# Residual stored to memory during the expert layers, 96 block slots, and expert blocks woven into the gate stretches

## What was changed

- The residual `x_res` shares its memory with slots 80 to 95 of `w_blk`, and `big`, `wbuf`, `scr` and the scores of tiles 0 and 1 share theirs with other slots, so that there are 96 slots. When an expert layer starts, `x_res` (2 MB) is stored to the output tensor; while the last v blocks run it is loaded back. The expert rows of tiles 0 and 1 are kept in `h_row` until then.
- With the slots, 24 blocks of u are woven into the first gate stretch (three in four rounds) and 32 of v into the second (one a round). Between the stretches are 32 pairs and 8 blocks of u.
- VectorE's gather steps in the gate stretches go from 21 each to 36 and 40; those placed elsewhere are changed to fit.
- Of tile 0 the first four heads are numbered one by one (`first_head`), and the gathers of a head start when it is numbered; 14 u steps run among them.
- ScalarE's gelu and exp calls are put at other places, two or three gelu calls into each gate stretch.

```diff
...
@@ -55,20 +55,25 @@
 LAG, WAIT = 32, 4
 GROUPS_16 = STEPS // TOPK
 HALF = NKEY // 2
-SLOTS = 70
+SLOTS = 96
 SPARE = SLOTS - HALF
+X_SLOT = SLOTS - 16
+SC_SLOT = HALF
+U_GATES = 24
 PAIRS = NKEY // 2
 BATCH = 8
 SUBS = DTOK // BATCH
 CHUNK_ORDER = [(0, 0), (0, 1), (2, 1), (2, 0), (3, 1), (3, 0), (1, 0), (1, 1)]
 LATER_ROWS = list(range(8, 16)) + list(range(8))
-FIRST_V = list(range(16, HALF)) + list(range(SPARE, 16)) + list(range(SPARE))
-U_SLOTS = list(range(16, HALF)) + list(range(16)) + list(range(HALF, SLOTS)) + FIRST_V[:NKEY - SLOTS]
+FIRST_V = list(range(SPARE, HALF)) + list(range(16, SPARE)) + list(range(16))
+U_SLOTS = (list(range(16, HALF)) + list(range(16)) + list(range(X_SLOT, SLOTS)) + list(range(SC_SLOT, SC_SLOT + 8)) +
+           list(range(SPARE, HALF)) + list(range(SC_SLOT + 8, X_SLOT)))
 U_BLOCKS = U_SLOTS[:HALF] + [s + HALF - SPARE for s in U_SLOTS[HALF:]]
-V_SLOTS = FIRST_V + list(range(32, SLOTS)) + list(range(SPARE, 32))
+V_SLOTS = FIRST_V + list(range(X_SLOT, SLOTS)) + list(range(SPARE, X_SLOT))
 V_BLOCKS = V_SLOTS[:HALF] + [s + HALF - SPARE for s in V_SLOTS[HALF:]]
 SCORE_PAIRS = (24, 28)
-EARLY_GELUS, LATE_GELUS = {5: 0, 13: 1, 21: 2, 31: 3}, {38: 5, 44: 6, 50: 7, 56: 8, 62: 9}
+EARLY_GELUS, LATE_GELUS = {10: 1, 24: 2, 31: 3}, {47: 6, 52: 7, 56: 8, 59: 9}
+GATE_GELUS = ({14: 4, 29: 5}, {3: 10, 15: 11, 28: 12})
...
@@ -158,7 +163,7 @@
         psum = ctx.enter_context(nc.psum_tensor("psum", [P, 8, 512], F32))
-        x_res = sb("x_res", [P, LAT, D])
+        w_blk = sb("w_blk", [P, SLOTS, DTOK])
         mod_row = sb("mod_row", [P, 6 * D])
         ident = sb("ident", [P, P])
         ones = sb("ones", [P, P])
@@ -168,6 +173,15 @@
         ssq = sb("ssq", [P, 8])
         rms = sb("rms", [P, 8])
         rinv = sb("rinv", [P, 8])
+
+
+        def flat(ap):
+            return ap.rearrange("p a b -> p (a b)")
+
+        big = flat(w_blk[:, 0:32, :])
+        wbuf = flat(w_blk[:, 32:64, :]).rearrange("p (b n) -> p b n", b=2)
+        scr = flat(w_blk[:, SC_SLOT:SC_SLOT + 16, :])
+        x_res = flat(w_blk[:, X_SLOT:SLOTS, :]).rearrange("p (t d) -> p t d", t=LAT)
...
@@ -271,8 +282,7 @@
             def tmp2(name, shape, dt=F32):
                 return scope.enter_context(nc.sbuf_tensor(name, shape, dt))
-            w_blk = tmp2("w_blk", [P, SLOTS, DTOK])
-            v_ring = tmp2("v_ring", [P, RING + 2, D])
+            v_ring = tmp2("v_ring", [P, RING, D])
             u_blk = tmp2("u_blk", [P, DRING, D])
             v_blk = tmp2("v_blk", [P, DRING, D])
             h_row = tmp2("h_row", [P, GT, D])
@@ -284,12 +294,9 @@
             tab = tmp2("tab", [P, DT, 3, SEL])
             tab_t = tmp2("tab_t", [P, 3, DTOK])
             top_i = tmp2("top_i", [P, CROWS, TOPK], U32)
-            best = tmp2("best", [P, CHEADS, TOPK])
             pos = tmp2("pos", [P, CHEADS, TOPK], U32)
...
-            soft = tmp2("soft", [P, CHEADS, TOPK])
-            soft_e = tmp2("soft_e", [P, CHEADS, TOPK])
             soft_s = tmp2("soft_s", [P, 2, CHEADS])
             gate = tmp2("gate", [P, GT, SEL])
...
         part_f, ids_f = (o1_odd[:, 4 + 2 * b:6 + 2 * b, :] for b in range(2))
+        best, soft, soft_e = (o1_even[:, b, :].rearrange("p (h k) -> p h k", h=CHEADS) for b in range(3))
         u_buf = [mod_row[:, j * D:(j + 1) * D] for j in range(RING)]
         v_buf = [v_ring[:, j, :] for j in range(RING)]
-        dump = v_ring[:, RING, :]
...
+        dump = flat(o2[:, 1, :, :])
         h_tok23 = flat(w_blk[:, 0:8, :]).rearrange("p (t d) -> p t d", t=DT)
         h_q = w_blk[:, 8:16, :]
         keys = flat(w_blk[:, 16:24, :])
         q_t = w_blk[:, 24:26, :]
-        scores01 = flat(v_ring[:, RING - 2:RING + 2, :]).rearrange("p (t s) -> p t s", t=GT)
+        scores01 = flat(w_blk[:, SC_SLOT:SC_SLOT + 16, :]).rearrange("p (t s) -> p t s", t=GT)
...
@@ -426,20 +431,27 @@
                 sp.dma_start(keys, a["keys"][layer]).then_inc(in_keys, 16)
                 for i in range(DRING):
                     u_load(layer, i)
+                sp.wait_ge(h_ready, TT + LAT + 2 * LAT * layer)
+                sp.dma_start(out.rearrange("(t p) d -> p t d", p=P), x_res[:, :, :]).then_inc(x_out, 16)
                 for m in (2, 3, 0, 1):
                     weights(m % 2, a["q_w"][layer, m], 4096)
                 for i in range(DRING, HALF):
                     u_load(layer, i)
                 for i in range(DRING):
                     v_load(layer, i)
-                for i in range(HALF, SLOTS):
+                for i in range(HALF, HALF + U_GATES + DRING):
                     u_load(layer, i)
-                for i in range(SLOTS, NKEY):
+                for j in range(SPARE):
+                    v_load(layer, j + DRING)
+                    u_load(layer, HALF + U_GATES + DRING + j)
+                for i in range(HALF + U_GATES + DRING + SPARE, NKEY):
                     u_load(layer, i)
-                    if i - SLOTS + 1 >= DRING:
-                        v_load(layer, i - SLOTS + 1)
-                for i in range(NKEY - SLOTS + 1, NKEY):
+                for i in range(SPARE + DRING, NKEY):
                     v_load(layer, i)
+                    if i == HALF + 16 + DRING:
+                        sp.wait_ge(vb_done, layer * NKEY + HALF + 16)
+                        sp.wait_ge(x_out, (layer + 1) * 16)
+                        sp.dma_start(x_res[:, :, :], out.rearrange("(t p) d -> p t d", p=P)).then_inc(x_in, 16)
...
                         k = layer * STEPS + i
-                        if i % CSEL == 0:
+                        if i % CSEL == 0 or i < CSEL and i % TOPK == 0:
                             pool.wait_ge(idx_ready, n.take(idx_ready))
                         if i >= RING:
                             pool.wait_ge(u_done, k - RING + 1)
@@ -535,8 +548,6 @@
                     if i >= LAG:
                         s = i - LAG
                         k = layer * STEPS + s
-                        if s == 3:
-                            pool.wait_ge(idx_ready, 4 * layer + 2)
...
@@ -777,6 +788,11 @@
                         act.wait_ge(tab_ready, 2 * layer + 1)
                     if p == SCORE_PAIRS[1]:
                         act.wait_ge(tab_ready, 2 * layer + 2)
+                    if p == HALF // 2:
+                        act.wait_ge(x_out, (layer + 1) * 16)
+                        act.wait_ge(idx_ready, 7 * layer + 5)
+                    if p == PAIRS - 4:
+                        act.wait_ge(idx_ready, 7 * layer + 7)
...
@@ -812,14 +828,14 @@
                     if s == 4:
                         exps()
                     if s == 14:
-                        exps()
+                        gelus(0)
                     q_copy(s)
...
                 for p in range(HALF // 2):
                     evict_pair(p)
-                    if p in (4, 11, 18, 26):
+                    if p in (1, 6, 13, 21, 27):
                         exps()
                     if p in EARLY_GELUS:
                         gelus(EARLY_GELUS[p])
@@ -829,21 +845,21 @@
                 act.wait_ge(tab_ev, n.own(tab_ev))
                 for i in range(SUBS):
                     one_hots(0, i)
-                    if i % 8 == 5 and i // 8 < SPARE // 2:
-                        evict_pair(HALF // 2 + i // 8)
-                    if i == 24:
-                        gelus(4)
-                for p in range(SLOTS // 2, PAIRS):
+                    if i % 8 in (2, 5, 7):
+                        evict_pair(HALF // 2 + 3 * (i // 8) + (2, 5, 7).index(i % 8))
+                    if i in GATE_GELUS[0]:
+                        gelus(GATE_GELUS[0][i])
+                for p in range((HALF + U_GATES) // 2, PAIRS):
                     evict_pair(p)
-                    if p in (42, 48):
+                    if p in (50, 55):
                         exps()
                     if p in LATE_GELUS:
                         gelus(LATE_GELUS[p])
                 for i in range(SUBS):
                     one_hots(1, i)
-                    if i == 12:
-                        gelus(10)
-                for g in range(11, GROUPS_16):
+                    if i in GATE_GELUS[1]:
+                        gelus(GATE_GELUS[1][i])
+                for g in range(13, GROUPS_16):
                     gelus(g)
...
@@ -1179,15 +1195,16 @@
                         tables(0)
                 tables(1)
                 for i in range(SUBS):
-                    if i % 4 == 0 and i // 4 < SPARE:
-                        u_block(HALF + i // 4)
+                    if i % 4 < 3:
+                        u_block(HALF + 3 * (i // 4) + i % 4)
                     gates(0, i)
-                for j in range(NKEY - SLOTS):
+                for j in range(SPARE):
                     v_block(j)
-                    u_block(SLOTS + j)
+                    u_block(HALF + U_GATES + j)
+                for i in range(HALF + U_GATES + SPARE, NKEY):
+                    u_block(i)
                 for i in range(SUBS):
```

(75 more changed lines are left out.)

## The program it belongs to

```python
def peer(x, q_w, keys, u, v):              # 16,384 experts, u and v: [16384, 1024]
    q = (xb @ q_w).reshape(-1, 8, 2, 128)
    s = einsum('thkc,hknc->thkn', q, keys)             # 8 heads x 2 x 128 scores for each token
    s1, i1 = top_k(s[:, :, 0], 16); s2, i2 = top_k(s[:, :, 1], 16)
    cand = s1[..., :, None] + s2[..., None, :]         # 256 candidates for each head
    top, pos = top_k(cand, 16)
    idx = take(i1 * 128 + i2, pos)                     # 16 experts for each head, 128 for each token
    g = softmax(top)
    a = gelu(einsum('td,thkd->thk', xb, u[idx]))
    return einsum('thk,thkd->td', g * a, v[idx])
# each layer: x = x + m[2] * mixer(...); x = x + m[5] * peer(modulate(x, ...), ...)
```

## Where the time went without the edit

| | us |
|---|---|
| time before, median of 3 runs (3768.09 to 3771.15) | 3768.73 |
| profiled execution, time | 3769.41 |
| profiled execution, span | 3767.6 |
| busy: PE, DVE, POOL, ACT | 3360.5, 2729.0, 1454.0, 944.5 |
| L1169 gate products on PE, busy, 4 gate stretches | 383.7 |
| L1656 and L1253, one u step and one v step on DVE | 1.225, 1.288 |

### Profiler output for the unedited kernel

One profiled execution on the slowest core, in us unless ns is written; L12 is line 12 of the kernel. 1 busy time (PEld: TensorE's weight loads), 2 busy tenths in 40 slices (PEclk: granted clock), 3 DMA queues, 4 the chain that ended last, 5 costly groups with the idle time before them and its releaser, 6 DMA issues. The chain is left out here.

```text
span 3767.6 us, 36935 instructions
## 1 busy us (share of the span) xinstructions
PE 3360.5 (89%) x12618; PEld 2289.0 (61%) x12618; DVE 2729.0 (72%) x5033; ACT 944.5 (25%) x2060; POOL 1454.0 (39%) x1341
## 2 busy tenths in 40 slices
PE   7999999889999889999988884999978999988991
PEld 4555555545888776666673331788877666666440
DVE  5788787732899879956386666599978966468667
ACT  2233343311211382000480002221156010075000
POOL 0233233200134434456136662023443447425775
PEclk7999999989999868999868996999976999976995
DMA  5222333223479958999559994269975999856997
GB/s 206 90 95 95 103 112 111 95 89 117 145 260 351 355 177 301 375 376 409 197 182 375 409 405 144 95 207 334 331 295 187 385 355 405 347 160 236 409 409 279
DMA packets 245036, 942.96 MB, mean 250 GB/s; under 512 B 28017, under 2 KB 28145, under 8 KB 239601
## 3 DMA queue, kind: packets, MB, share of 16 engines
q0 software_dynamic: 147456, 536.94, 38.9%
q1 hardware_dynamic: 95376, 381.65, 27.0%
q10 hardware_dynamic: 2016, 22.02, 1.6%
HBM read 938.40 MB, written 2.10 MB: 250 GB/s over the span
## 5 line engine op out<-in xcount | busy, mean ns | idle before, releaser
L533 POOL DMA_INDIRECT mod_row<-in_u,ids x512 | 641.1, 1252 | 1466.5 <-DVE dots L1656 1012.9
L1152 PE MATMUL psum<-v_blk,w_blk 128*128 128x512 f32 x2048 | 947.7, 614 | 35.7 <-DMA v_blk<-in_v 31.7
L875 PE MATMUL psum<-h_d,u_blk 128*128 128x256 f32 x4096 | 939.0, 387 | 29.2 <-DMA u_blk<-in_ut 20.2
L875 PEld LDWEIGHTS psum<-h_d,u_blk 128*128 128x128 f32 x4096 | 793.4, 195 | 201.1 <-issue 64.1
L1253 DVE SCALAR_TENSOR_TENSOR y_acc<-v_ring,wts,y_acc 128x1024 f32<-128x1024 f32 x508 | 654.1, 1288 | 179.5 <-DMA v_ring<-in_v,ids 172.5
L1656 DVE CUSTOM_DVE_ANT_0 mod_row<-mod_row,h_row 128x1024 f32<-128x1024 f32 x512 | 626.0, 1225 | 153.1 <-DMA mod_row<-in_u,ids 147.9
L1152 PEld LDWEIGHTS psum<-v_blk,w_blk 128*128 128x128 f32 x2048 | 395.1, 197 | 510.0 <-issue 406.5
L543 POOL DMA_INDIRECT v_ring<-in_v,ids x512 | 604.4, 1180 | 258.5 <-issue 149.5
L875 PE MATMUL psum<-h_t,wbuf 128*128 128x512 f32 (+1 forms) x1152 | 424.9, 526 | 0.0
L781 ACT ACTIVATE w_blk<-psum 128x512 f32<-128x512 f32 x128 | 76.2, 597 | 1156.6 <-PE psum L875 1131.0
L796 ACT ACTIVATE o<-iota,tab_t 128x128 f32<-128x128 f32 x1024 | 312.4, 387 | 104.7 <-PE psum L1169 104.2
(11 more groups left out here) (244 smaller groups left out, 3195.7 us busy)
## 6 DMA issues: line engine op xcount, KB each, us to landing
u_blk<-in_ut SPq DMA_DIRECT2D x256, 512.0 KB, 6.7
v_blk<-in_v SPq DMA_DIRECT2D x256, 512.0 KB, 6.8
wbuf<-in_mod_wt SPq DMA_DIRECT2D x80, 512.0 KB, 3.3
wbuf<-in_q_w SPq DMA_DIRECT2D x12, 2048.0 KB, 8.4
wbuf<-in_xbc_w ACTq DMA_DIRECT2D x7, 2048.0 KB, 7.9
wbuf<-in_mod_w SPq DMA_DIRECT2D x4, 2048.0 KB, 11.1
wbuf<-in_out_w SPq DMA_DIRECT2D x4, 2048.0 KB, 7.8
mod_row<-in_u,ids POOLq DMA_INDIRECT x512, 8.3
```

Source lines behind the costliest of these rows:

```text
L533: pool.indirect_dma_start(u_buf[k % RING], None, a["u"], bass.IndirectOffsetOnAxis(ids[:, i:i + 1], 0)).then_inc(u_full[k % RING], 16)
L875: ins = mm(dst, lhs(j), rhs(j), start=(j == 0), stop=(j == k - 1))
L1152: ins = mm(psum[:, 4 + 2 * t + h, :], w_blk[:, V_SLOTS[i], t * P:(t + 1) * P], v_blk[:, k % DRING, h * 512:(h + 1) * 512], start=(i == 0), ...
```

## On the chip

Change in run time: -6.3%.

| | us |
|---|---|
| before, median | 3768.61 |
| after, median of 4 runs (3525.60 to 3536.72) | 3531.93 |
| ratio after to before, 95% interval | 0.937, 0.9353 to 0.9387 |
| profiled execution of after, time and span | 3536.72, 3535.0 |

What follows compares the result with a forecast made beforehand. Bounds: ScalarE in gate stretches; TensorE and DMA both full between them before, DMA's 271 us over TensorE's 241 after. Terms gave -110 us a layer, -220 for two, less 20 us given back: 3,565 us, between 3,480 and 3,665.

Steps and rivals of the forecast that it cites:

- the first gate stretch: First gate stretch of each layer, with 24 blocks (81 us) beside 96 us of gate products: 170 us instead of 155.
- The stretch between: Between a layer's two gate stretches: 395 to 270 us, from 241 us of TensorE and 271 us of DMA traffic.
- the second gate stretch: Second gate stretch of each layer, with 32 blocks (110 us) beside 96 us: 190 us instead of 150.
- The sum: Stage terms for each layer: 15 - 125 + 40 - 5 - 25 - 10 = -110 us, -220 for two layers.
- 136 us: Gate stretch before the change: ScalarE sets the pace at 4.24 us a round, 136 us for 32 rounds.
- The strongest way to the other side: Gate stretches: clock stays near 0.65, 56 blocks cost 5.2 us each, about 3,790 us; chance of slower 0.04.
- the end of a layer: Behind the v blocks, 14 v steps left instead of 22: 25 us less than 77.
- The numbering: Numbering experts head by head saves some 10 us for each layer.
- given back: Whole kernel: 20 us lost to 8 MB more traffic and new waits in ScalarE's order.
- the v blocks alone: Stage of v blocks alone in each layer: stays near 230 us, counted as -5 us.

## Afterwards

### Why the prediction was right, and where its terms were off

**Main cause.** Between the two gate stretches TensorE is full at clock 1.00, 3.35 us a block; in the gate stretches it had idle time, and ran at a mean clock of 0.64 to 0.66. The change moves 44 blocks a layer from there to here. The stretch between fell from 406 to 408 us to 282 to 283 us, while the first gate stretch grew by 13 us and the second by 26 to 29 us. With nothing but the woven blocks put back the kernel took 3757.5 us against 3531.9: 226 of the 237 us hang on them.

**What a woven block costs.** The prediction let 44 blocks, 147 us of TensorE, lengthen the two gate stretches by 15 and 40 us. They grew by 13 and 26 to 29 us. The mechanism was right and the second gate stretch mis-sized. The sum took the gate products at 96 us, which is their time at the low clock, beside a forecast of a high clock; with them 32 blocks of v (110 us) would make 206 us, and the 190 us that it used come from neither. At clock 1.00 the gate products take 63 us a stretch, and 32 rounds of one v block (3.45 us) and one round of gate products (1.97 us) make 173 us; measured were 167.

The 13 us of the first gate stretch agree with the forecast for another reason than the one given. With the gather steps of before put back in the kernel after, and the woven blocks left, this stretch took 140 us, as long as in the kernel before (138 to 140 us): its 18 added blocks cost nothing. Its growth comes from VectorE's gather steps, 36 instead of 21, which the sum did not count there. In the kernel before, 18 and 26 products of a block's size added to the two gate stretches cost 48 us in the two layers, 0.55 us each on average: 23 to 25 us for the 26 in the second stretch, and -3 and 2 us for the 18 in the first.

**What set the pace before.** The prediction had ScalarE set it, at 8 x 0.387 + 1.148 = 4.24 us a round. This adds up the mean times of one-hot matrices that overlap: the 208 of them were busy for 63.5 us, 2.44 us for eight, so ScalarE needs 3.6 us a round, 115 us for 32 rounds, and the stretch took 138 us. ScalarE waited for TensorE (16.8 us), TensorE at its low clock waited for ScalarE and between rounds (21 us), and neither was full. That 136 us came out near the measured length is luck; that there was room for more work on TensorE was right.

**The clock.** The strongest way to the other side was that the granted clock stays near 0.65 in the gate stretches, for about 3,790 us. Forecast was 0.85 or more, and it rose to 1.00 in most rows there, with a mean of 0.95 to 0.98 over each gate stretch. In the kernel before TensorE was counted busy for 84% of gate stretch 1 of layer two, but at a mean clock of 0.66, with waits between rounds. Counted busy was not full: when the kernel before was given more products in the same places, the clock went to 1.00 and a gate product from 371 to 272 ns. So the blocks paid a part of their own way. The groups by line in the second gate stretch of layer two tell it too, first of the kernel before (3315 to 3450 us; busy us, mean ns of one, idle before):

```profile
L1169 PE MATMUL psum<-o_even,o 128*128 128x64 f32 x240 | 45.7, 371 | 14.9 <-ACT o L799 14.3 <-issue 0.6
...
L1152 PE MATMUL psum<-v_blk,w_blk 128*128 128x512 f32 x40 | 27.8, 859 | 0.0
```

then of the kernel after (3090 to 3245 us):

```profile
L1168 PE MATMUL psum<-v_blk,w_blk 128*128 128x512 f32 x237 | 108.3, 599 | 0.0
...
L1185 PE MATMUL psum<-o_even,o 128*128 128x64 f32 x240 | 28.4, 272 | 0.0
```

A record of a v block took 859 ns at the low clock and takes 599 ns now, a gate product 371 and 272 ns, and TensorE's 14.3 us of waits for ScalarE's one-hot matrices are gone. The Trainium skill (page "TensorE: Matmul & The Clock Gate", section "HAM oscillation — how this bites in real kernels") describes a kernel in which TensorE's waits for DMA bring the clock down, so that the next products start slow. The trace agrees in direction, with 0.64 to 0.66 before and 0.95 to 0.98 with the waits filled; here the waits were for ScalarE and between rounds, none in the two gate stretches of layer two longer than 3.1 us.

**The stretch between.** Forecast 270 us, from 38 MB of blocks and 70 gather steps at 409 GB/s; measured 282 and 283 us. The DMA share is 1.00 over the stretch of layer two, but the rate 386 GB/s on average, as it reached 409 GB/s only in its second half: in the first VectorE numbers experts (145 of 151 us busy) and 367 GB/s flow. Then, for 100 us, VectorE waits 33 us for gathered rows at 409 GB/s. TensorE ran out of blocks 24.5 us before the end and stood still. In this last part VectorE hardly waited for gathers (2.4 us of 30) and ran its steps one behind the other, again beside 409 GB/s, so both were full at once, and no run tells them apart. The bound moved from TensorE to the gather steps, as the sum had it, but not to the DMA engines alone. The Trainium skill gives 435 GB/s as the ceiling of the ports into SBUF and about 358 GB/s as a core's share of its memory (page "DMA: Bandwidth & Descriptors", section "Where 436 GB/s comes from"); the highest rate that lasts in these traces, with one core at work, lies between the two, at 409 to 410.

**The gather steps.** The prediction counted the moved steps only as 25 us at the end of a layer; measured were 33 us in layer one and 37 us in layer two. It took 14 v steps left there instead of 22. In the kernel before 29 and 35 v steps ran after the last v block, since VectorE was behind with the steps placed ahead of it; in the kernel after it was 14 in each layer. What the sum used without saying so is that blocks and steps need each other. The kernel before takes 3769 us, that after without the woven blocks 3757.5, that after without the moved steps 3637.7, and with both 3531.9. (The last three also have 96 slots, the residual in memory and the numbering by head.) The blocks alone win 132 us and the steps alone 12, together 237. With steps alone VectorE and the gathers stand idle for 107 us of layer two in a stretch that TensorE bounds; with blocks alone TensorE stands still for 55 us of layer two at the end of a stretch that the gather steps bound.

**The numbering.** Forecast 10 us a layer. With the first four heads numbered together again the kernel took 3536.5 us against 3531.9, with intervals that overlap, and gate stretch 1 of layer two began at the same time. This term was wrong: gathers did start earlier, by 34 us, but the steps ahead of the first gate stretch are 68 either way, VectorE is busy for 23.5 of 25 us there, and TensorE has 64 blocks of its own to do until then.

**What was given back.** The prediction took off 20 us for 8 MB more traffic and new waits. The profiled traffic rose from 942.96 to 951.36 MB; its price alone wasn't measured. The residual is loaded back in both layers while the DMA engines are full; the v blocks alone took 7 us more in layer two and 1 us less in layer one, so that no price can be read there either.

**The sum.** For each layer -110 us were forecast, and 20 us for both given back; measured were -118 and -115 us. The second gate stretch came out 11 to 14 us a layer better than its term, the end of a layer 8 to 12 us and the first gate stretch 2 us better; the numbering was 10 us worse, the v blocks alone 4 to 12 us, the stretch between at most 2 us. With the 20 us given back, which no single stage shows as such, that is the 33 us between the forecast of 3,565 us and the time. That the total came so close is in part luck, as terms that were off by 10 us and more stood on both sides.

### What to carry to other kernels

Read the busy share of TensorE together with its granted clock: 84% at 0.66 was room for 18 blocks of 3.35 us at no cost in the first gate stretch, and for 26 at about 1 us each in the second. Where records of one engine overlap, take its time for a round from busy time and not from the mean of one record: here 3.6 us and not 4.24. When work moves from a stretch that one engine bounds into the idle time of another, look at once which engine bounds the emptied stretch next, and move some of its load as well: here the second move was worth 12 us alone and 106 us beside the first. Starting a chain earlier gained nothing here, since the same engine still had the same amount to do before the next meeting point.

### What the runs showed that was not expected

- With products added between its rounds, the kernel before ran nearly all of its gate stretches at clock 1.00, and the price of an added product fell to a sixth of its own length (0.55 of 3.35 us), since the gate products beside it took 61 instead of 96 us a stretch.
- In the first gate stretch, 36 gather steps make VectorE set the length (151 to 153 us); with 21 steps TensorE does (140 us, busy throughout). The second stretch, with a v block in each round, is TensorE's (25.00 of 25 us busy, 167 to 168 us) with 21 steps as with 40.
- In the kernel after VectorE and GpSimd stand idle for 57 us of layer one and 43 us of layer two before the last v block, with 14 v steps still to run behind it. VectorE's program waits there for the last v block before it goes on, and no run put these steps ahead of that wait, so what it would bring is open. A row of layer two shows the idle time:

```profile
3450.00:3475.00 25.00, 25.00 (x59) 10.93 (x58) 0.00 (x0) 1.51 (x2) 0.00 (x0) 1.00 0.58 213
```
